# Two-layer hybrid trunk on eight cores: mask, bias and selection matrix built on the chip

### What is the reference?

```python
def chunked_spatial_gating(u, v, v_gain, w_s, b_s):
    ...
    mixed = jnp.einsum('hts,bcshd->bcthd', w, vc) + b_s.T.astype(v.dtype)[None, None, :, :, None]
    return (u * mixed.reshape(B, S, H, Dh)).reshape(B, S, H * Dh)

def causal_block_attention(q, k, v):
        ...
        causal = (q0 + jnp.arange(ATTN_BLOCK))[:, None] >= jnp.arange(kend)[None, :]
        s = jnp.where(causal, s, -1e30)
        p = jax.nn.softmax(s, axis=-1).astype(v.dtype)

def peer_layer(h, w_q, sub_keys, expert_u, expert_v):
        ...
        idx = jnp.take_along_axis(cand_i.reshape(T, PEER_HEADS, PEER_TOPK * PEER_TOPK), best_pos, axis=-1)
        gate = jax.nn.softmax(best_s, axis=-1).astype(xb.dtype)
        act = jax.nn.gelu(jnp.einsum('thkd,td->thk', expert_u[idx], xb))
        return jnp.einsum('thk,thkd->td', gate * act, expert_v[idx])
```

### Which lines change?

The constants lose the gate's bias (256 columns), the causal mask (256) and `stack_sel` (192), and gain one column, `both`. A new transfer on ScalarE's queue loads two rows of 640 numbers. Two matmuls spread them over 128 partitions into bank 6, ScalarE copies that to `spread`, and GpSimd turns its first half into the mask. GpSimd also copies `stack_sel` out of the identity. One of TensorE's three dummy matmuls at the start goes. SyncE's program is unchanged but for the width of `consts`.

```diff
@@ -104,9 +104,9 @@
 REST_AT = 6
 WARM_AT_END = {11: 1, 12: 1, 13: 1, 14: 2}
-CONSTS = [("conv_cols", 5 * KC), ("lat_gain", QCH + KVCH), ("col_gain", 2), ("gm_bias", 4 * SLOT),
+CONSTS = [("conv_cols", 5 * KC), ("lat_gain", QCH + KVCH), ("col_gain", 2), ("both", 1),
           ("halo", 1), ("set_mask", 2 * SETS), ("group_sel", 2 * GROUPS), ("tok_mask", 4 + 4), ("v_gain", 4),
-          ("rope_gain", 2 * ROPE), ("ident3", STACK), ("stack_sel", 2 * PARTS * STACK), ("causal", SEQ), ("gm_causal", NBLK * SLOT), ("taps", KC * TAPS)]
+          ("rope_gain", 2 * ROPE), ("ident3", STACK), ("gm_causal", NBLK * SLOT), ("taps", KC * TAPS)]
 CONST_AT = {}
 for _name, _n in CONSTS:
     CONST_AT[_name] = (sum(w for _, w in CONSTS[:len(CONST_AT)]), _n)
@@ -168,6 +168,9 @@
         consts = sb("consts", [P, CONST_W])
         gains = sb("gains", [P, 4 * KC])
         pos_i = sb("pos_i", [P, 3], I32)
+        core_rows = sb("core_rows", [2, SEQ + 4 * SLOT + P])
+        spread = sb("spread", [P, SEQ + 4 * SLOT])
+        stack_sel = sb("stack_sel", [P, 2, PARTS * STACK])
         ident = sb("ident", [P, P])
         ident_twice = sb("ident_twice", [P, P])
         ones = sb("ones", [P, P])
@@ -234,12 +237,11 @@
         conv_cols = shaped(const("conv_cols"), (5, KC))
         lat_gain, col_gain, halo = const("lat_gain"), const("col_gain"), const("halo")
         v_gain = const("v_gain")
-        gm_bias = shaped(const("gm_bias"), (4, SLOT))
+        causal, gm_bias = spread[:, 0:SEQ], shaped(spread[:, SEQ:SEQ + 4 * SLOT], (4, SLOT))
         set_mask = shaped(const("set_mask"), (2, SETS))
         group_sel = shaped(const("group_sel"), (2, GROUPS))
         tok_mask = [const("tok_mask")[:, 0:4], const("tok_mask")[:, 4:8]]
         rope_gain = shaped(const("rope_gain"), (2, ROPE))
-        stack_sel = shaped(const("stack_sel"), (2, PARTS * STACK))
         gm_causal = shaped(const("gm_causal"), (NBLK, SLOT))
         taps = shaped(const("taps"), (KC, TAPS))
@@ -451,6 +453,8 @@
             pool.affine_select(out=ident[:, :], in_=ident[:, :], compare_op=ALU.not_equal, fill=1.0, base=0,
                                pattern=[[-1, P]], channel_multiplier=1).then_inc(S("c_ident"), 1)
             pool.wait_ge(S("c_ident"), 1)
+            pool.tensor_copy(stack_sel[:, :, :].rearrange("p i (m k) -> p i m k", k=STACK),
+                             ident[:, 0:2 * STACK].rearrange("p (i k) -> p i k", k=STACK).unsqueeze(2).broadcast_to([P, 2, PARTS, STACK]))
             of, to = (v.rearrange("p (t k) -> p t k", k=SLOT) for v in (ident, ident_twice))
             pool.tensor_copy(to[:, :, 0:WIN], of[:, :, 0:WIN])
             pool.tensor_copy(to[:, :, WIN:SLOT], of[:, :, PAIR_AT:WIN]).then_inc(S("c_ident"), 1)
@@ -473,6 +477,8 @@
             pool.wait_ge(S("in_const"), 16)
+            pool.wait_ge(S("rows_kept"), 1)
+            pool.tensor_scalar(causal, causal, const("both"), NEG, ALU.is_gt, ALU.mult).then_inc(S("masked"), 1)
             w = TOPK * SIDE
             pool.tensor_copy(sel[:, :].rearrange("p (k m) -> p k m", m=w),
                              const("ident3", PARTS * STACK).unsqueeze(2).broadcast_to([PARTS * STACK, STACK, w])
@@ -759,7 +765,12 @@
         @block.tensor
         def _(pe):
             pe.wait_ge(S("c_ones"), 1)
-            keep_warm(pe, 3, 7)
+            keep_warm(pe, 2, 7)
+
+            pe.wait_ge(S("in_rows"), 16)
+            pe.matmul(bank[6][:, 0:SEQ], ones[0:2, :], core_rows[:, 0:SEQ], start=True, stop=True)
+            pe.matmul(bank[6][:, SEQ:SEQ + 4 * SLOT], core_rows[:, SEQ + 4 * SLOT:], core_rows[:, SEQ:SEQ + 4 * SLOT],
+                      start=True, stop=True).then_inc(S("rows_spread"), 1)
             for k in range(KC):
                 pe.wait_ge(S("h0"), k + 1)
@@ -799,6 +810,7 @@
             pe.wait_ge(S("c_ident"), 1)
+            pe.wait_ge(S("rows_kept"), 1)
             pe.wait_ge(S("lat_scaled"), 1)
             for c in range(KVCH):
                 for blk in range(NBLK):
@@ -1113,6 +1125,9 @@
         @block.scalar
         def _(act):
             act.dma_start(gains[:, :], t["gains"]).then_inc(S("in_gains"), 16)
+            act.dma_start(core_rows[:, :], t["rows"]).then_inc(S("in_rows"), 16)
+            act.wait_ge(S("rows_spread"), 1)
+            act.activation(spread[:, :], bank[6][:, :], ACT.Copy).then_inc(S("rows_kept"), 1)
             for c, to in zip(X_CUTS, X_CUTS[1:]):
                 for k in range(c, to):
                     act.wait_ge(S(f"slab_landed{first['x_lat'] + k}"), 16)
@@ -1560,12 +1575,13 @@
                 dve.tensor_scalar(kT[0:QK, 2 * g:2 * g + 2, :], bank[KV_BANK[g]][0:QK, :].rearrange("p (h k) -> p h k", k=SEQ),
                                   col_gain[0:QK, 1:2], None, ALU.mult).then_inc(S("kT_dve"), 1)
+            dve.wait_ge(S("masked"), 1)
             for pair in range(2):
                 dve.wait_ge(S("scores"), pair + 1)
                 for m in range(2):
                     h = 2 * pair + m
                     a = dve.scalar_tensor_tensor(out=prob[:, h, :], in0=bank[pair][:, m * SEQ:(m + 1) * SEQ],
-                                                 scalar=q_scale[:, h:h + 1], in1=const("causal"), op0=ALU.mult, op1=ALU.add)
+                                                 scalar=q_scale[:, h:h + 1], in1=causal, op0=ALU.mult, op1=ALU.add)
                 chain(a)
                 dve.tensor_reduce(stat[:, 10, 2 * pair:2 * pair + 2], prob[:, 2 * pair:2 * pair + 2, :], AX.X, ALU.max,
                                   negate=True).then_inc(S("s_max"), 1)
@@ -1712,8 +1728,6 @@
         col_gain = _np.ones((P, 2), f32)
         col_gain[0:NOPE, 0], col_gain[0:NOPE, 1] = a["mla_q_gain"][0, 0:NOPE], a["mla_k_gain"][0, 0:NOPE]
         c["col_gain"] = col_gain
-        bias = gm_b[:, tok % P].reshape(4, 2, 1, SLOT)
-        c["gm_bias"] = _np.broadcast_to(bias, (4, 2, GD, SLOT)).transpose(1, 2, 0, 3).reshape(P, 4 * SLOT)
         gate_slot = _np.concatenate([_np.ones(SLOT, bool), real, _np.ones(SLOT - WIN, bool)])
         c["halo"] = _np.where(gate_slot, 0.0, NEG)[:, None]
         part = _np.arange(P)
@@ -1732,10 +1746,10 @@
         rope = _np.concatenate([a["mla_q_gain"][0, NOPE:], a["mla_k_gain"][0, NOPE:]])
         c["rope_gain"] = _np.broadcast_to(rope, (P, 2 * ROPE))
         c["ident3"] = (part[:, None] % STACK == _np.arange(STACK)).astype(f32)
-        copies = _np.arange(PARTS * STACK) % STACK
-        c["stack_sel"] = (part[:, None] == _np.concatenate([copies, copies + STACK])).astype(f32)
         both = _np.concatenate([tok, tok])
-        c["causal"] = _np.where(both[:, None] >= order[None, :], 0.0, NEG)
+        c["both"] = both[:, None]
+        bias = gm_b[:, tok % P].reshape(4, 2, SLOT).transpose(1, 0, 2).reshape(2, 4 * SLOT)
+        rows = _np.concatenate([_np.stack([order, 0 * order]), bias, part[None, :] // GD == _np.arange(2)[:, None]], axis=1).astype(f32)
         first_, last_ = order[0:P], _np.tile(order[P:P + EXTRA], EXTRAS)
         same = [(src[:, None] // P == tok[None, :] // P) & (src[:, None] <= tok[None, :]) for src in (first_, last_)]
@@ -1750,7 +1764,7 @@
         pos[:, 0:NBLK] = positions[order].reshape(NBLK, P).T
         pos[:, NBLK] = positions[both]
         x_lat = _np.concatenate([x[order].T.reshape(KC, P, SEQ), a["w_in"][0, :, 2 * GH * GD:].reshape(KC, P, LAT)], axis=2)
-        own = {"gains": gains, "consts": consts, "gm_w": w, "pos": pos, "x_lat": x_lat}
+        own = {"gains": gains, "consts": consts, "gm_w": w, "pos": pos, "x_lat": x_lat, "rows": rows}
         ins.append({**shared, **{k: _np.ascontiguousarray(v) for k, v in own.items()}})
     nc = _bacc.Bacc("TRN2", target_bir_lowering=False, num_devices=CORES)
```

### Where does the old version spend its time?

How to read it: one execution, slowest core, us unless ns; L and a number is a source line. 1 busy time by engine, 2 the same in 40 slices (tenths; PEclk the granted TensorE clock), 3 DMA queues, 4 the chain that set the end, 5 groups by cost and what they waited for, 6 DMA issues and landing times.

```text
span 458.7 us, 6334 instructions; the slowest of 8 cores (450.6 to 458.7 us)
## 1 busy us (share of the span) xinstructions
PE 336.5 (73%) x2293; PEld 126.4 (28%) x2293; DVE 247.1 (54%) x675; ACT 140.9 (31%) x392; POOL 114.0 (25%) x184
## 2 busy tenths in 40 slices
PE   6999878757785667656676668799956778675764
PEld 3443444534111101101111102288645212110110
DVE  0634652653864685357643443439469695854433
ACT  1153551663241141111411111243653342231111
POOL 2201000061434233232332330006306243233200
PEclk9999998979657555555555555679977655555555
DMA  7999999969999999999999999999998999999993
GB/s 199 323 321 340 321 326 313 334 212 292 336 334 336 339 344 337 339 315 334 336 336 333 339 343 330 317 339 310 303 328 309 311 326 322 342 343 335 340 336 155
DMA packets 26832, 146.00 MB, mean 318 GB/s; under 512 B 3120, under 2 KB 3248, under 8 KB 14640
## 3 DMA queue, kind: packets, MB, share of 16 engines
q0 software_dynamic: 13840, 99.62, 64.8%
q1 hardware_dynamic: 12816, 45.95, 30.8%
q10 hardware_dynamic: 144, 0.02, 0.0%
HBM read 145.44 MB, written 0.13 MB: 317 GB/s over the span
## 4 chain that ended last, share of the span: by engine, by line
DMA 48%; PE 28%; DVE 14%; ACT 6%; issue 3%; POOL 0%; DVEq 0%; POOLq 0%; ACTq 0%
DMA sb_arena<-uv,sb_idx 46%; PE wide L571 10%; DVE sb_junk L1382 5%; PE bank L700 3%; PE bank L769 2%; PE bank L771 2%; DMA sb_gains<-gains 1%; PE bank L786 1%; PE wide L598 1%; ACT sb_wv L1101 1%; PE bank L549 1%; PE bank L825 1%; ACT sb_block_out L973 1%; PE wide L825 1%; PE wide L683 1%
## 5 line engine op out<-in xcount | busy, mean ns | idle before, releaser
L1382 DVE SCALAR_TENSOR_TENSOR sb_junk<-wide,sb_arena 128x1024 bf16<-128x1024 f32 x94 | 115.1, 1224 | 132.0 <-DMA sb_arena<-uv,sb_idx 103.0
L700 PE MATMUL bank<-sb_arena,sb_wv 128*32 128x256 f32 x752 | 98.7, 617 | 86.8 <-ACT sb_wv L1101 86.5
L513 POOL DMA_INDIRECT sb_arena<-uv,sb_idx x94 | 91.3, 971 | 250.3 <-PE bank L700 163.9
L683 PE MATMUL wide<-sb_stack,sb_sel 96*128 96x512 bf16 x188 | 93.0, 598 | 0.0
L1094 ACT ACTIVATE sb_acts<-sb_dots 128x1 f32<-128x1 f32 x94 | 19.0, 202 | 197.0 <-DVE sb_junk L1382 196.9
L700 PEld LDWEIGHTS bank<-sb_arena,sb_wv 128*32 128x32 f32 x752 | 18.6, 138 | 166.3 <-ACT sb_wv L1101 164.6
L571 PE MATMUL wide<-sb_ring,sb_h_win 128*32 128x128 f32 (+2 forms) x640 | 47.1, 345 | 6.1 <-ACT sb_stack L1027 4.7
L571 PEld LDWEIGHTS wide<-sb_ring,sb_h_win 128*64 128x64 f32 (+1 forms) x640 | 35.2, 148 | 14.0 <-ACT sb_stack L1027 5.1
L683 PEld LDWEIGHTS wide<-sb_stack,sb_sel 96*128 96x128 bf16 x188 | 13.1, 112 | 66.8 <-issue 65.6
L1101 ACT ACTIVATE sb_wv<-sb_gate_w,sb_acts 128x4 f32<-128x4 f32 x94 | 27.9, 297 | 3.1
L397 POOL TENSOR_TENSOR sb_arena<-sb_arena,sb_consts 128x992 f32<-128x992 f32 x4 | 8.7, 2162 | 38.2 <-DVEq L1634 38.2
(11 more groups left out here) (270 smaller groups left out, 355.8 us busy)
## 6 DMA issues: line engine op xcount, KB each, us to landing
sb_ring<-w_q SPq DMA_DIRECT2D x32, 512.0 KB, 20.0
sb_ring<-pw SPq DMA_DIRECT2D x22, 512.0 KB, 16.6
sb_ring<-w_in_gm SPq DMA_DIRECT2D x8, 512.0 KB, 17.4
sb_ring<-w_out SPq DMA_DIRECT2D x8, 512.0 KB, 20.3
sb_ring<-x_lat SPq DMA_DIRECT2D x8, 464.0 KB, 11.4
sb_arena<-uv,sb_idx POOLq DMA_INDIRECT x94, 21.1
sb_ring<-mla_w_uq SPq DMA_DIRECT2D x3, 384.0 KB, 19.6
sb_ring<-mla_w_ukv SPq DMA_DIRECT2D x2, 512.0 KB, 20.7
```

Source lines behind the costliest of these rows:

```text
L513: pool.indirect_dma_start(uv[n % UV][:, :], None, t[f"uv{layer}"], bass.IndirectOffsetOnAxis(ap=idx[:, sg, q:q + 1], axis=0)).then_inc(S(f ...
L683: a = pe.matmul(wide[n % 2][:, cols], sel[:, col * P:(col + 1) * P], stack[which][:, cols], start=True, stop=True)
L700: a = pe.matmul(bank[half][tile * GROUP:(tile + 1) * GROUP, 0:width], wv[:, n % WV, at:at + GROUP], uv[n % UV][:, D + width * tile:D + wid ...
L1382: dve.scalar_tensor_tensor(out=junk[:, :], in0=wide[n % 2][:, :], scalar=1.0, in1=uv[n % UV][:, 0:D], op0=ALU.mult, op1=ALU.mult, accum_ou ...
```

### How long did it take before?

| what | value |
|---|---|
| time of the profiled execution | 460.55 us |
| its span, slowest core (core 3) | 458.7 us |
| spans of the eight cores | 450.6 to 458.7 us |
| TensorE matmuls busy | 336.5 us (73%) |
| VectorE busy | 247.1 us (54%) |
| ScalarE busy | 140.9 us (31%) |
| GpSimd busy | 114.0 us (25%) |
| moved by DMA | 146.00 MB, mean 318 GB/s |
| chain that ended last | DMA 48%, PE 28%, DVE 14%, ACT 6% |

### What was expected?

The prediction took TensorE to bound the start: 0.98 us for the pair plus 0.1 to 0.2 us for the wait, about 1.1 us, with savings worth nothing, gave 459.0 + 1.1 = 460.1 us, range 458.8 to 461.6 us.

### What happened to the run time?

The kernel now needs 0.56% more time.

| | before | after |
|---|---|---|
| time, median of 8 runs each | 459.02 us | 462.02 us |
| ratio, 95% interval | 1 | 1.0056, 1.0033 to 1.0080 |
| profiled execution: its time, span of its slowest core | 460.55 us, 458.7 us (core 3) | 461.50 us, 459.7 us (core 5) |
| moved by DMA | 146.00 MB | 145.64 MB |
| mean over the 8 cores: first slab scaled and ready | 5.94 us | 5.82 us |

The change makes the kernel slower by 0.56%, 2.6 us. The two medians lie 3.0 us apart, which is also within the interval (1.5 to 3.7 us). The lower rows of the table are read from the timeline of each of the eight cores and averaged. A group of slab matmuls has a slow and a fast duration: 2.29 or 1.24 us for four over 288 columns, 1.54 or 0.86 us for two over 384. "At full speed from" is worked out from the last group at the start that takes longer than its fast duration, by how much longer it takes.

What follows compares the result with a forecast made beforehand.

Steps and rivals of the forecast that it cites:

- TensorE, not the transfers, bounds the start, and a delay there reaches the end: At the start, slowest core's waits stay on TensorE from 6.82 to 34 us; added TensorE work moves everything behind it.
- The 360 KB less of constants are worth nothing: Constants behind the x_lat slabs: about 1.1 us of transfer at 320 GB/s, off the chain of waits, so worth nothing.
- the transfers run dry near 93 us and so swallow what was saved: Further on, near 93 us, the transfers run dry, their ring being full, which swallows what was saved before.
- ScalarE's copy and GpSimd's mask and selection fit into idle time: Added work on ScalarE and GpSimd: claimed to fit into idle time.
- The wait for the rows adds only 0.1 to 0.2 us to the slab's own lateness: TensorE ahead of the first slab: rows land at 6.8 to 7.2 us, the wait costing 0.1 to 0.2 us.
- The pair costs 0.98 us, half of its slow 1.95 us, because the speed rises at the same moment as before: Two 256-column matmuls ahead of the first slab: 1.95 us of slow time, costing half if the speed rises as before.
- The full 1.95 us plus a late landing would give 461.5 us: Upper case at the start: the pair costs its full 1.95 us and the rows land late, giving 461.5 us.
- The dropped dummy filled idle time and was worth nothing: TensorE's start: the removed dummy matmul only filled idle time, worth nothing.

### Why was the prediction right in its direction, and too small by more than half?

The main cause of the loss: two matmuls that contract over only two partitions stand ahead of the first slab of the input projection. They take 2.0 us there, and TensorE comes to its full speed only 5.1 us behind the first slab's start, instead of 2.6 us. The kernel got slower by 0.56% (0.33 to 0.80%), 2.6 us. With the pair moved to the fifth slab, and three dummy matmuls at the start as before the change, the ratio to the kernel before was 0.9979 (0.9945 to 1.0013). With two such matmuls put in place of the third dummy of the old kernel, and nothing else of the change, it was 1.0059 (1.0025 to 1.0093). The times do not separate that kernel from the changed one, but the start does. The matmul that begins the latents' projection started 1.5 us later than before there, and 2.55 us later in the changed kernel. The other microsecond goes with the wait for the rows: the changed kernel's pair starts at 5.7 us in the mean of the cores, the pair that waits for nothing at 4.6 us.

- **TensorE, not the transfers, bounds the start, and a delay there reaches the end: right.** In the means of the eight cores the latents' matmul starts 2.55 us later (33.89 to 36.44 us), the first index matmul of the retrieval layer 2.4 us later (90.7 to 93.1 us), and the time is up by 2.6 us.
- **The 360 KB less of constants are worth nothing: right at the start, and not contradicted by the time.** Without the pair, the rest of the change measured a ratio of 1.0019 (0.9979 to 1.0059), and the latents' matmul started at 34.11 us, not earlier than the 33.89 us of before. The reason given, that the transfers run dry near 93 us and so swallow what was saved, was read from the slowest core. There they stand still for 3.8 us between 86 and 102 us, on three other cores for no more than 0.5 us. That nothing on the chain waits for the constants is enough of a reason for the start.
- **ScalarE's copy and GpSimd's mask and selection fit into idle time: not contradicted.** The kernel without the pair and the one with the pair moved hold all of them, and neither is slower clear of noise (1.0019 and 0.9979).
- **The wait for the rows adds only 0.1 to 0.2 us to the slab's own lateness: right in size where it can be read.** On four cores the pair waited for the rows, and started 0.12 us behind the moment at which the first slab's data was ready, in the mean (from 0.17 us ahead of it to 0.67 us behind it). Those cores get the pair's whole 2.0 us on top of their slab's lateness. On the other four the rows were there when the dummies ended at 4.6 us, and the slab was ready 0.3 to 0.5 us later, so most of the pair's time showed there too.
- **The pair costs 0.98 us, half of its slow 1.95 us, because the speed rises at the same moment as before: this step failed.** The pair's length was right (2.0 us). But full speed came at 12.8 us in the mean instead of 8.6 us. So nothing was given back: the first slab started 1.67 us later, although its data was ready 0.12 us sooner, and from there to the latents' matmul the kernel took 28.73 us instead of 27.86 us, 0.87 us more. The two add up to the 2.55 us, where 1.1 us was forecast, less than the measured interval of 1.5 to 3.7 us holds. On core 2 TensorE worked without a gap from 2.57 us and still ran the first slab at half speed (2.29 us for four matmuls that took 1.32 us before).
- **The full 1.95 us plus a late landing would give 461.5 us: near in size, by another path.** The measured ratio on 459.0 us is 461.6 us. But the first slab was delayed by less than that sum (1.67 us), and the rest was slow time behind the pair (0.87 us), which no term of the prediction held. That the outcome lies close to this upper case is in part luck.
- **The dropped dummy filled idle time and was worth nothing: open.** Dropping it alone measured a ratio of 1.0016 (0.9995 to 1.0036). Full speed came 4.1 us behind the first slab's start instead of 2.6 us, and the latents' matmul started at 33.88 us (before 33.89 us). Whether that costs time at the end stays open.

The decisive comparison is one of height alone. With two full dummies and two matmuls over two partitions TensorE was busy to 6.6 us, and no core was at full speed before 9.9 us (mean 11.8 us). With four full dummies, over all 128 partitions, it was busy to 6.2 us, and seven of the eight cores were at full speed between 5.9 and 8.6 us; the eighth was so too, but lost it behind 1.76 us of idling and had it back at 12.7 us (mean 8.2 us). Counted from the slab's readiness the first kernel reached the latents 1.9 us later. The Trainium skill, "TensorE: Matmul & The Clock Gate", Part 1, says that the array's clock is slow by default and that sustained matmul activity releases it. With full-height matmuls this case's runs agree (seven cores by 8.6 us); with the thin ones TensorE was busy without a gap from 2.6 us and slow until 9.9 us or later. The same page, under "Architectural detail: the array is 16× 32×32, not 1× 128×128", describes the array as built of blocks 32 rows high. No run here put a height between 2 and 128 ahead of the first slab, so where the effect ends is open.

Four full dummies ahead of the pair did not repair the changed kernel (ratio 1.0058). On four cores full speed came before or at the pair, and the latents' matmul was back at 33.4 to 33.7 us. On the others it started at 36.7 to 38.2 us, and those set the time. It was not only the rows' late landing: on one of those four the rows were there when the dummies ended, but TensorE was still slow, and with the pair next it stayed slow until 14.4 us. On another the pair ran at full speed behind 1.4 us of idling, and the speed fell to half at 9.4 us. What the change would cost with a pair of full height was not tried.

### What carries over to other kernels?

Ahead of the first dense matmul, put no thin matmuls (over a few partitions) on TensorE. Its speed is still low there, and thin ones cost twice: once their own slow time, here 2.0 us, and once by keeping the following work slow, here 0.9 us in the mean. A small construction like this belongs where TensorE is already fast (1.06 us at the fifth slab against 2.0 us at the start) and off the first wait. And bytes saved in a transfer that nothing on the chain waits for were worth nothing here. A hole in the transfers further on is a reason to doubt such a saving, but read it on every core, not on the slowest alone.

### What did the runs show of the hardware?

- Matmuls over two partitions did not bring TensorE to speed. All eight cores of the run with two full and two thin dummies started their first slab at 6.61 or 6.62 us, busy since 2.61 us, and reached full speed between 9.9 and 12.6 us; with four full dummies seven cores had it between 5.9 and 8.6 us.
- Full speed can be lost again at the start. With four full dummies core 2 stood idle for 1.76 us, began its slab at full speed, and was back at half speed from 9.2 to 12.6 us by the granted clock, though it worked without a gap from 7.9 us. With four full dummies ahead of the thin pair core 3 did the same from 9.4 us on, behind 1.4 us of idling and the pair.
- A thin matmul is no cheaper than a tall one: a pair over 256 columns took 2.0 us over two partitions, and three full dummies of the same width took 2.93 us, which makes 1.95 us for two.
- Between slow and full speed the durations of the same form differ by a factor of 1.85 (2.29 and 1.24 us), near the ratio of the levels 1.2 and 2.4 GHz. Until the first rise the profile's granted clock reads 1.00 all the same, and only the durations show the speed. A fall behind it is in the granted clock: 0.50 from 9.5 to 12.25 us on core 2 of the run with four full dummies.
- The moment of the rise scatters from core to core by up to 6 us in the kernel before (5.5 to 12.0 us), latest where the first slab's data came late (6.2 us and later) and TensorE had stood idle.
